# Starting the row-max sweeps of an attention among the gate projections of a decoder layer

### What does this kernel compute?

```python
h = x @ W_in + b_in                     # c_q, c_kv, k_pe, z_a, u, v, z_b, g_a, g_b
# branch A: causal attention, 8 heads of 64 + 32 key columns, 64 value columns
s = einsum('bqhd,bkhd->bhqk', q, k) * scale
p = softmax(where(causal, s, -inf), axis=-1)
y_a = einsum('bhqk,bkhd->bqhd', p, v) * silu(z_a)
# branch B: u is gated by v, mixed inside chunks of 128 tokens
mixed = einsum('gts,bcsgd->bctgd', tril(w_s), layer_norm(gelu(v))) + b_s
y_b = gelu(u) * mixed * silu(z_b)
merged = sigmoid(g_a) * (y_a @ w_oa) + sigmoid(g_b) * (y_b @ w_ob)
x = layer_norm(alpha * x + merged @ w_out)
```

### What was edited?

`work_order` replaces `attention_plan` and now also orders zb, u, mixing and za. Six sweeps stand in the first round of zb and u tiles, ten in each of the three later rounds, four among the za tiles of the first group and eight in each of the three others: 64 of the 160 stand ahead of the attention's slots, where 16 did. The first 40 of them use one pair of banks, so that each waits for the reductions of the one before it; zb and u have two banks each where they had three. The last four mixed chunks are placed ahead of the first four za tiles, and the za groups run in the order 3, 0, 1, 2. Two staging buffers for weights are added, loads of late weights are placed by that order, and the buffers for the merged product and the output weights change places. The merge has one semaphore for each of its two products, its order of matmuls is as before, and the first output tiles wait for 62 of its 64 steps instead of all.

```diff
-FIRST = 16
-def attention_plan():
+ZORD = (3, 0, 1, 2)
+ONE_BANK = 40
+def work_order():
...
+    plan = []
+    group = 0
+    def sweeps(n):
+        nonlocal group
+        for _ in range(n):
+            plan.append(("max",) + groups[group][0:2] + (group,))
+            group += 1
+    for p in range(4):
+        if p == 0:
+            plan += [("zb", 0, 0), ("zb", 0, 1), ("u", 0, 0), ("u", 0, 1)]
+            sweeps(1)
+            for what, tc in (("zb", 2), ("zb", 3), ("u", 2), ("u", 3)):
+                plan.append((what, 0, tc))
+                sweeps(1)
+            sweeps(1)
+            continue
+        for tc in range(NT):
+            plan += [("mix", p - 1, tc), ("zb", p, tc)]
+            sweeps(1)
+        plan.append(("yb", p - 1))
+        for tc in range(NT):
+            plan.append(("u", p, tc))
+            sweeps(2 - tc % 2)
+    for q in range(4):
+        for tc in range(NT):
+            if q == 0:
+                plan.append(("mix", 3, tc))
+            plan.append(("za", q, tc))
+            sweeps(2 if q else 1)
+        if q == 0:
+            plan.append(("yb", 3))
...
-    plan = [("max",) + groups[n][0:2] + (n,) for n in range(FIRST)]
...
-        if group < len(groups) and groups[group][0] < now + NU:
+        if group < len(groups):
...
+        def sweep_bank(n):
+            return 4 if n < ONE_BANK else 4 + 2 * (n % 2)
...
-                b = 4 + 2 * (g % 2)
-                if g >= 2:
+                b = sweep_bank(g)
+                if g == 0:
+                    w.wait_ge(v_v1, V_DONE[5])
+                    w.wait_ge(d_kpe, 64)
+                    w.wait_ge(d_rot, 128)
+                elif g <= ONE_BANK:
+                    w.wait_ge(v_max, max_done[g - 1])
+                else:
+                    w.wait_ge(v_mix, 16)
                     w.wait_ge(v_max, max_done[g - 2])
...
-            for tc in range(NT):
-                mixed(3, tc)
...
-            w.wait_ge(a_zb, 16)
-            w.wait_ge(a_u, 16)
-            w.wait_ge(v_mix, 16)
...
-                    sweep(*plan[n][1:])
...
+                if s_[0] == "zb":
...
+                    if n >= 2:
+                        w.wait_ge(a_zb, n - 1)
+                    project(ring(2 * p), tc, ps[:, n % 2, :]).then_inc(p_zb, 1)
+                elif s_[0] == "u":
...
+                    project(ring(2 * p + 1), tc, ps[:, 2 + n % 2, :]).then_inc(p_u, 1)
+                elif s_[0] == "mix":
+                    mixed(s_[1], s_[2])
+                elif s_[0] == "za":
...
+                    project(ring(8 + q), tc, ps[:, n % 4, :]).then_inc(p_za, 1)
+                elif s_[0] == "max":
                     sweep(u, s_[2], s_[3])
...
+            for it in range(32):
+                gate(it)
+                gate_b(it)
+                product(it)
+                product_b(it)
...
-            w.wait_ge(a_m, 64)
-            w.wait_ge(v_m, 64)
             for t in range(16):
+                w.wait_ge(a_m, 62 if t < 2 else 64)
+                w.wait_ge(v_m, 62 if t < 2 else 64)
```

More of the change, by code:

```diff
@@ L86, in sweep_time @@
         return (400 if whole else 800) + 2.5 * (a + b)
-    plan = [("max",) + groups[n][0:2] + (n,) for n in range(FIRST)]
+    LAST = len(UNITS) - 2
     pe = act = dve = pool = 0
-    exp_end, sweep_end, row_there, sums_free, gated = [], [0] * FIRST, {}, {}, {}
-    for u in range(8):
+    exp_end, sweep_end, row_there, sums_free, gated = [], [0] * group, {}, {}, {}
+    for u in range(groups[group][0]):
         row_there[u] = 0
     pending = []
-    group = FIRST
-    all_sweeps = sum(sweep_time(n) for n in range(FIRST, len(groups)))
-    all_exps = sum(exp_time(n) for n in range(len(slots)) if slots[n][0] < len(UNITS) - 2)
+    all_sweeps = sum(sweep_time(n) for n in range(group, len(groups)))
+    all_exps = sum(exp_time(n) for n in range(len(slots)) if slots[n][0] < LAST)
     swept = weighed = 0
@@ L121, in attention_plan @@
             pending.append((u, j, slot))
-            if u < len(UNITS) - 2:
+            if u < LAST:
                 weighed += exp_time(slot)
@@ L214, in build @@
                                                 for t_ in (kT, qT) for k in range(2)]
+        early += [tmpf[:, 0:1024], tmpf[:, 1024:2048]]
+        PLAIN = (0, 1, 6, 7)
         bm, bk, gq, gkv = col[:, 0:32], col[0:64, 32:33], col[:, 33:36], col[:, 36:37]
@@ L253, in build @@
         V4 = Vp[:, :].rearrange("k (t c) -> k t c", t=16)
-        mg = kT
-        wOut = qTf[:, 0:8192].rearrange("p (c n) -> p c n", c=8)
+        mg = qT
+        wOut = kTf[:, 0:8192].rearrange("p (c n) -> p c n", c=8)
         fours = lambda ap: ap.rearrange("p (a b) -> p a b", a=4)
-        xrow = [fours(qTf[:, 8192 + i * 2048:8192 + (i + 1) * 2048].bitcast(F32)) for i in range(4)]
-        xrow += [fours(tmpf[:, i * 1024:(i + 1) * 1024]) for i in range(3)]
+        xrow = [fours(kTf[:, 8192 + i * 2048:8192 + (i + 1) * 2048].bitcast(F32)) for i in range(4)]
+        xrow += [fours(tmpf[:, 2048:3072])]
         xrow += [fours(ZA[:, i * 2048:(i + 1) * 2048])[:, :, 256:512] for i in range(4)]
@@ L263, in build, with gates, merge_of, merge_bank @@
         NX = len(xrow)
-        TA = [Vp[:, i * 2048:i * 2048 + 1024].bitcast(F32) for i in range(3)]
-        TB = [Vp[:, i * 2048 + 1024:i * 2048 + 2048].bitcast(F32) for i in range(3)]
+        twos = lambda ap: ap.rearrange("p (a b) -> p a b", a=2)
+        TA = [twos(Vp[:, i * 2048:i * 2048 + 1024].bitcast(F32)) for i in range(3)]
+        TB = [twos(Vp[:, i * 2048 + 1024:i * 2048 + 2048].bitcast(F32)) for i in range(3)]
+        def gates(it):
+            return TA[it % 3], TB[it % 3]
+        def merge_of(it):
+            return divmod(it, NT)
+        def merge_bank(it):
+            return 4 * (it % 2)
         lnG, lnB = Vp[:, 6144:8192].bitcast(F32), Vp[:, 8192:10240].bitcast(F32)
@@ L285, in build @@
             "d_pos", "d_col", "d_cst", "d_bv", "d_one", "d_kpe", "d_rot", "d_ln"))
-        d_st = [sem("d_st%d" % i) for i in range(NEARLY)]
-        d_x = [sem("d_x%d" % i) for i in range(12)]
+        d_st = [sem("d_st%d" % i) for i in range(NEARLY + 2)]
+        d_x = [sem("d_x%d" % i) for i in range(10)]
         d_out = [sem("d_out%d" % i) for i in range(NR)]
@@ L297, in build @@
             "p_lat", "p_sq", "p_kpe", "p_ex", "p_q", "p_b2", "p_v", "p_zb", "p_u", "p_mix", "p_za"))
-        p_max, p_s, p_pv, p_ga, p_gb, p_ab, p_o = (sem(n) for n in (
-            "p_max", "p_s", "p_pv", "p_ga", "p_gb", "p_ab", "p_o"))
+        p_max, p_s, p_pv, p_ga, p_gb, p_a, p_b, p_o = (sem(n) for n in (
+            "p_max", "p_s", "p_pv", "p_ga", "p_gb", "p_a", "p_b", "p_o"))
         a_sin, a_lat, a_r, a_k, a_vv, a_qn, a_v, a_zb, a_u, a_za = (sem(n) for n in (
@@ L345, in build @@
             for r_ in range(3):
-                if 17 + 3 * m + r_ < 36:
-                    group(17 + 3 * m + r_)
+                if 12 + NRING + 3 * m + r_ < 36:
+                    group(12 + NRING + 3 * m + r_)
             o_in.append(piece(w_o[m], 1024, wOut[:, m, :], 0))
         o_in.append(piece(w_o[7], 1024, wOut[:, 7, :], 0))
+        NLATE = g_in[12 + NRING + 2] - 1
         def stage(i):
-            return i % NEARLY if i < NE else (i - NE) % 2
+            if i < NE:
+                return i % NEARLY
+            return (i - NE) % 2 if i < NLATE else PLAIN[(i - NLATE) % 4]
         def uses(i):
@@ L360, in before, with closes @@
             return max([k for k in range(i) if stage(k) == stage(i)], default=-1)
-        plan = attention_plan()
+        def closes(s_):
+            if s_[0] == "zb" and s_[2] == 3:
+                return 2 * s_[1]
+            if s_[0] == "u" and s_[2] == 3:
+                return 2 * s_[1] + 1
+            if s_[0] == "za" and s_[2] == 3:
+                return 8 + s_[1]
+            return None
+        plan = work_order()
         NSLOT = sum(1 for s_ in plan if s_[0] == "s")
@@ L392, in group_done @@
                 m, r_ = divmod(i - 12, 3)
-                w.wait_ge((p_ga, p_gb, p_ab)[r_], 4 * m + 4)
+                w.wait_ge((p_ga, p_gb, p_b)[r_], 4 * m + 4)
         def heads(u):
@@ L414, in load @@
                 w.wait_ge(g_cast, before(i) + 1)
-                if stage(i) >= 2:
+                if stage(i) not in PLAIN:
                     e.dma_start(out=early[stage(i)][:, 0:n // 256, :],
@@ L449, in sync, with scatter_row @@
             scatter_q(3)
-            first_late = g_in[12 + NRING - 1]
-            for i in range(NE + 4, first_late):
+            for i in range(NE + 4, g_in[NRING + 1]):
                 load(i)
-            for u, (c, h) in enumerate(UNITS):
+            def scatter_row(u):
+                c, h = UNITS[u]
                 w.wait_ge(v_nt, u + 1)
@@ L458, in sync @@
                                 in_=nmT[u % NU][32 * b:32 * b + 4, :]).then_inc(d_row[u % NU], 16)
[L459 to L463, removed]
+            for s_ in plan:
```

(195 more changed lines are left out.)

### What does the profiler show before the change?

The page is one execution under the profiler, slowest core; times in us unless marked ns, Lnnn a source line. Parts: engine busy times, 40 slices in busy tenths (PEclk is TensorE's granted clock), DMA queues, the critical chain, the costliest instruction groups (busy, mean ns, idle before and its releaser), DMA issues.

```text
span 720.0 us, 11362 instructions; the slowest of 8 cores (717.0 to 720.0 us)
## 1 busy us (share of the span) xinstructions
PE 641.7 (89%) x3150; PEld 286.9 (40%) x3210; DVE 412.9 (57%) x658; ACT 395.1 (55%) x674; POOL 257.8 (36%) x260
## 2 busy tenths in 40 slices
PE   3798979969979978999999999879999999999993
PEld 1343324424434534444444344324444444444441
DVE  5765768733354478888888888602222222223776
ACT  0565774674533378878778788873222222323664
POOL 4654233534540124211111111103444444443986
PEclk9999999979998999999999999999999999999997
DMA  8973034302221000010000000000644444511634
GB/s 262 302 229 103 15 104 104 118 1 63 84 63 56 29 3 1 1 61 1 2 1 1 2 1 1 1 1 1 204 176 147 127 137 122 171 59 30 234 147 176
DMA packets 26637, 60.15 MB, mean 84 GB/s; under 512 B 3152, under 2 KB 14928, under 8 KB 26448
## 3 DMA queue, kind: packets, MB, share of 16 engines
q1 hardware_dynamic: 26144, 58.96, 25.4%
q10 hardware_dynamic: 432, 0.45, 0.3%
HBM read 48.85 MB, written 8.39 MB: 79 GB/s over the span
## 4 chain that ended last, share of the span: by engine, by line
PE 72%; issue 8%; ACT 7%; DVE 6%; DMA 4%; POOL 1%; DVEq 0%; SPq 0%; ACTq 0%; POOLq 0%
PE ps L650 27%; PE ps L884 9%; PE ps L935 8%; PE ps L849 6%; PE ps L897 6%; PE ps L923 4%; PE ps L919 4%; DMA wst<-xTc 3%; ACT tmp L1063 3%; PE ps L665 2%; PE ps L792 2%; ACT ZA L1029 1%; DVE ZA L1228 1%; DVE mx L1278 1%; DMA wst<-w_v 1%
## 5 line engine op out<-in xcount | busy, mean ns | idle before, releaser
L650 PE MATMUL ps<-xTb,wbf 128*128 128x512 bf16 x874 | 206.8, 386 | 13.2 <-DVE ZA L1258 4.2
L1063 ACT ACTIVATE tmp<-ps 128x512 bf16<-128x512 f32 (+1 forms) x320 | 159.2, 531 | 40.5 <-PE ps L884 19.7
L650 PEld LDWEIGHTS ps<-xTb,wbf 128*128 128x128 bf16 x896 | 86.9, 99 | 116.7 <-issue 18.3
L884 PE MATMUL ps<-qT,kT 97*128 97x512 bf16 (+1 forms) x320 | 110.0, 349 | 21.4 <-ACT tmp L1063 16.8
L1278 DVE TENSOR_REDUCE mx<-ps 128x2 f32<-128x1024 f32 x96 | 113.7, 1215 | 4.9 <-PE ps L849 3.4
L897 PE MATMUL ps<-tmp,Vp 128*128 128x512 bf16 (+3 forms) x299 | 96.8, 347 | 0.2
L1302 DVE SCALAR_TENSOR_TENSOR Vp<-Vp,ps 128x512 f32<-128x512 f32 x32 | 22.0, 688 | 126.6 <-PE ps L923 126.6
L849 PE MATMUL ps<-kT,qT 96*128 96x512 bf16 (+2 forms) x320 | 89.1, 347 | 2.8 <-DVE mx L1278 2.0
L600 POOL TENSOR_TENSOR tmp<-tmp,ZA 128x512 f32<-128x512 f32 x16 | 20.2, 1265 | 192.1 <-ACT tmp L1072 192.1
L1282 DVE TENSOR_REDUCE mx<-ps 128x1 f32<-128x128 f32 (+3 forms) x128 | 56.7, 484 | 35.3 <-PE ps L852 34.8
L612 POOL TENSOR_TENSOR kT<-Vp 128x512 bf16<-128x512 f32 x32 | 40.5, 1265 | 82.3 <-DVE Vp L1304 82.3
(11 more groups left out here) (144 smaller groups left out, 867.2 us busy)
## 6 DMA issues: line engine op xcount, KB each, us to landing
wst<-w_g SPq DMA_DIRECT2D x36, 512.0 KB, 4.4
out<-xTb SPq DMA_DIRECT2D x15, 512.0 KB, 2.6
wst<-w_o SPq DMA_DIRECT2D x8, 512.0 KB, 6.3
qT<-x SPq DMA_DIRECT2D x8, 512.0 KB, 5.6
wst<-xTc SPq DMA_DIRECT2D x7, 512.0 KB, 8.4
qT<-xTc SPq DMA_DIRECT2D x6, 512.0 KB, 10.7
wst<-w_v SPq DMA_DIRECT2D x4, 512.0 KB, 5.9
qT<-nmT SPq DMA_DIRECT2D x128, 0.2 KB
```

The source lines that it names most:

```text
L650: i = e.matmul(dst, lhsT=lhsT[:, dk, :], rhs=xTb[:, dk, ts(tc)], start=dk == 0, stop=dk == 7)
L884: i = e.matmul(ps[:, slot % 2, c0:512], lhsT=kT[0:97, h, j * 128:(j + 1) * 128], rhs=qT[0:97, h, c * 512 + c0:(c + 1) * 512], start=True, ...
L1063: e.activation(out=PT[slot % NP][:, c0:512], in_=ps[:, slot % 2, c0:512], func=AF.Exp, scale=QSCALE).then_inc(a_exp, 1)
```

### What were the times without the change?

| Row of the page | value |
|---|---|
| busy, share of the span | PE 641.7 us (89%), DVE 412.9 (57%), ACT 395.1 (55%), POOL 257.8 (36%) |
| sweeps, L849, 320 matmuls | 89.1 us busy; 2.8 us idle before them, 2.0 of it for the reductions of L1278 |
| full sweep reductions, L1278, 96 | 113.7 us busy, 1215 ns each |
| narrow sweep reductions, L1282, 128 | 56.7 us busy, 484 ns each |
| score matmuls, L884, 320 | 110.0 us busy, 21.4 us idle before them, 16.8 of it for the exponentials of L1063 |
| exponentials, L1063, 320 | 159.2 us busy, 531 ns each |

### What happened to the run time?

Change in run time: +2.9%.

The changed kernel takes 747.32 us (746.04 to 747.67, 4 runs) against 726.09 us before (723.68 to 726.26, 4 runs): the ratio is 1.029, with a 95% interval of 1.0266 to 1.0315. It is about 21 us slower.

The account below looks back on a forecast made before the run. It took TensorE to bound the za tiles and the two-bank exchange of scores and exponentials to bound the attention. Terms +20 +7 -12 -7 -1 = +7 us gave about 733 us, range 720 to 744 us.

Parts of the forecast that it names:

- Each sweep in front costs TensorE its matmuls, about 20 us: Before the attention, where TensorE is full: 48 moved sweeps at about 0.4 us each add about 20 us.
- Seven sweeps that directly follow another one wait for its reductions, about 7 us: Ahead of the attention, on the one bank pair: seven sweeps wait 0.5 to 1.2 us and two signals, adding about 7 us.
- The attention gets 12 us shorter: Attention, about 232 us: plain pairs return about 2.5 us; masked pairs, short tiles and slow start more; 12 us less altogether.
- A pause before the za tiles goes, 7 us with the slow clock: Spreading the last mixed chunks removes a 4.2 us pause and the lowered clock behind it, about 7 us together.
- The output starts 1 us earlier: Output product, after the attention: its earlier start saves 1 us.
- The rival: Attention: TensorE's sweep-filled order sets its pace; all 20 us return, kernel about 720 us; chance of over 0.2% faster 0.27.

### Why was the prediction wrong?

The main cause of the 21 us is that 48 sweeps (score matmuls that only serve the row maxima) were moved out of the attention, which got 0.6 us shorter, into the gate projections in front of it, which got 27 us longer. The attention hardly gets shorter because two PSUM banks for the scores, not TensorE's load, set its pace. With only those sweeps put back behind the attention's start and all else left as changed, the kernel took 720.64 us; with them moved it takes 747.32 us, and before the change it took 726.09 us.

The direction (slower) was right, at 733 us forecast; the size was a third of what was measured, and 747.32 us lies above the range of 720 to 744 us. By its terms:

- *Each sweep in front costs TensorE its matmuls, about 20 us.* This held. With the 48 sweeps taken out of it again the stage of zb, u and za shrank from 143.1 to 113.1 us, 30.0 us, which are these 20 us and the next term.
- *Seven sweeps that directly follow another one wait for its reductions, about 7 us.* The cause held, the size was small by 3 us: the trace has ten such waits in front, 9.7 us together. The seven in the rounds of zb and u, where all sweeps use one pair of banks, are 0.9 to 1.6 us each, 8.9 us together; the other three are short waits (0.9 us) among the za tiles, where two sweeps follow each tile.
- *The attention gets 12 us shorter.* This is the step that failed. It got 0.6 us shorter (233.7 against 234.3 us; the forecast had it at about 232 us before). The kernel before with 48 sweeps left out altogether had an attention of 235.3 us and took 725.38 us, no gain. The forecast had seen that two slots take 1.27 us without a sweep and 1.32 us with one, which is nothing to speak of, and had named the two score banks as the cause; that alone is 2.5 us. The other 9.5 us, a return for short tiles, masks and the start, no row showed. The mechanism was right and was not followed to its end. Even with its remaining sweeps spread evenly the changed kernel's attention took 229.5 us, 5 us less than before and not 12. That it is the banks is shown by the variant with a third score bank, which with the same sweeps in the same stage shortened the attention from 229.5 to 214.4 us.
- *A pause before the za tiles goes, 7 us with the slow clock.* Only in part: the wait for the last mixed chunk (4.2 us) is gone, but zb's third bank went with it, and PE waits 7.6 us for ScalarE early in the stage where it had waited 3.6 us. With 16 sweeps ahead, all else as changed, the stage is 2.7 us shorter than before, not 7. The forecast left out the bank that was taken away. (That the longer wait comes from the missing bank is read from the order of tiles; no run put the bank alone back.)
- *The output starts 1 us earlier.* The stages behind the attention are 1.8 us shorter.

The sum measured by stages is +20 +10 -0.6 -2.7 -1.8 = +25 us between the two profiled executions. The forecast's +7 misses 11 us in the attention, 4 us in the pause and 3 us in the waits, less 1 us at the output.

The rival, that TensorE's filled order sets the pace of the attention and all 20 us come back, is excluded by the run with 48 sweeps left out, and by the changed kernel with its sweeps spread evenly (743.30 us). The second also shows what was not forecast: the new order used its last sweep 87 us before the last score, TensorE then had idle time, and its granted clock fell from 1.00 to 0.83 (between its levels of 1.2 and 2.4 GHz). Spread evenly, the clock stays at 1.00 until the last 25 us, and the attention is 4.2 us shorter. In the kernel with 48 sweeps left out the clock fell too, to 0.96 in windows of 40 us: its attention took 232.4 us on the two cores with a granted clock of 0.99 and about 236 us on the five with 0.97 to 0.98. So the clock took back a return of 2 to 3 us there. The return of 48 sweeps in the attention is thus 2 to 5 us, of the 20 us that they occupy TensorE.

A matmul of 512 columns starts 0.22 us after the one before it in these traces, though each is shown as 0.38 us long, and this difference is how a TensorE shown 91 to 94% busy still had room that nobody waited for. The Trainium skill (TensorE: Matmul & The Clock Gate, Wait — 56ns, not 53.3ns?) gives N/2.4 + 2.5 ns from start to start of back-to-back matmuls at 2.4 GHz, 215.7 ns for 512 columns; the traces agree. In the Trainium skill the section Single matmul latency of the same page gives (398 + N)/2.4 ns at 2.4 GHz, 379 ns for 512 columns; the 0.38 us here are the same, but as a modelled length, so these runs do not measure it.

### What carries over to other kernels?

Before moving work out of a stage, ask whether the stage gets shorter without it: here the pace of two slots with and without a sweep (1.32 and 1.27 us) had said 2.5 us and no more, whatever the 90% of busy time on TensorE. Here filler work that sat in an exchange between two engines cost 2 to 5 us of its 20 us. Moved to a stage where one engine is full it cost its whole time, and a wait for each pair that shares a buffer. If the stage is held by a ring of two buffers, look for a third buffer first: taking a bank pair from the sweeps for it gave 15 us (743.30 to 728.59 us), with 64 sweeps still ahead of the attention. The third bank with only 16 sweeps ahead (720.64 us with two banks) was not run.

### What did the runs show that was not expected?

- Leaving out 48 of 144 sweeps (20 us of matmuls, 58 us of reductions) moved the time by 0.02%, inside its interval, and the granted clock in the attention fell from 0.99 to 1.00 down to 0.97 on half of the cores.
- Less work on TensorE went with a lower clock: 0.83 to 0.91 in the 60 us behind the last sweep, with TensorE busy 16.5 us of each 20, against 1.00 where sweeps filled the order (56.5 us of 60). The Trainium skill (TensorE: Matmul & The Clock Gate, A second HAM failure mode: psum-queue depth-cycling) tells of a clock that swings between its two levels when short idle times fall between matmuls that cycle through PSUM banks; the windows of the changed kernel agree with such a swing, at 0.83, in a stretch where no single wait of TensorE is over 1.23 us. In 480 to 500 us it was back at 1.00 with TensorE busy only 15.5 us of 20, which these runs do not explain.
